# A ScalarE copy of the two convolution pieces, in a decoder trunk on one core

**Trace summary.** The page is one execution under the profiler, slowest core; times in us unless marked ns, Lnnn a source line. Parts: engine busy times, 40 slices in busy tenths (PEclk is TensorE's granted clock), DMA queues, the critical chain, the costliest instruction groups (busy, mean ns, idle before and its releaser), DMA issues.

```text
span 1575.5 us, 22870 instructions
## 1 busy us (share of the span) xinstructions
PE 1519.8 (96%) x7331; PEld 1262.0 (80%) x7331; DVE 1333.8 (85%) x1489; ACT 1112.5 (71%) x1394; POOL 35.6 (2%) x47
## 2 busy tenths in 40 slices
PE   5999999999999998999999999999999999999997
PEld 3888778888788876888888888888888888888875
DVE  6888778878656767999999999999999999999997
ACT  2566544444455756888888888888888888888875
POOL 1000000000000001000000000000000000000100
PEclk9999899999989999999999999999999999999999
DMA  9976789998635437999999999999999999999990
GB/s 359 392 254 216 230 307 324 331 334 319 211 108 161 148 107 206 391 396 392 395 393 368 394 380 366 395 379 370 394 379 365 395 379 370 395 359 377 398 383 28
DMA packets 214307, 506.00 MB, mean 321 GB/s; under 512 B 16962, under 2 KB 17220, under 8 KB 214244
## 3 DMA queue, kind: packets, MB, share of 16 engines
q1 hardware_dynamic: 207072, 485.55, 84.9%
q0 software_dynamic: 4224, 13.75, 2.4%
q10 hardware_dynamic: 2948, 5.90, 1.0%
HBM read 498.05 MB, written 7.09 MB: 321 GB/s over the span
## 4 chain that ended last, share of the span: by engine, by line
PE 88%; DVE 6%; ACT 3%; issue 1%; DMA 1%; SPq 0%; DVEq 0%; ACTq 0%
PE PS L1589 27%; PE PS L1591 27%; PE PS L1590 27%; PE PS L1594 4%; PE PS L1917 2%; DVE w_lo L976 2%; DMA raw<-in_ada_w 1%; DVE area L1067 1%; PE PS L1619 1%; ACT area L627 1%; DVE grow L1027 0%; DVE area L1027 0%; ACT w_hi L561 0%; PE PS L1994 0%; ACT xn L577 0%
## 5 line engine op out<-in xcount | busy, mean ns | idle before, releaser
L976 DVE TENSOR_TENSOR w_lo<-raw,w_hi 128x1024 fp32r<-128x1024 f32 x604 | 722.6, 1222 | 127.7 <-ACT w_hi L561 112.3
L561 ACT ACTIVATE w_hi<-raw 128x1024 fp32r<-128x1024 f32 x604 | 629.7, 1058 | 238.8 <-PE PS L1591 228.9
L1589 PE MATMUL PS<-w_hi,hT_hi 128*128 128x512 f32 x1280 | 506.2, 395 | 10.8 <-DVE area L1067 5.4
L1591 PE MATMUL PS<-w_hi,hT_lo 128*128 128x512 f32 x1280 | 500.4, 391 | 0.0
L1590 PE MATMUL PS<-w_lo,hT_hi 128*128 128x512 f32 x1280 | 500.3, 391 | 0.0
L1589 PEld LDWEIGHTS PS<-w_hi,hT_hi 128*128 128x128 f32 x1280 | 241.5, 189 | 63.4 <-DVE area L1067 6.1
L976 DVE TENSOR_TENSOR w_lo<-area,w_hi 128x1024 fp32r<-128x1024 f32 x224 | 266.6, 1222 | 22.3 <-ACT w_hi L561 17.4
L1591 PEld LDWEIGHTS PS<-w_hi,hT_lo 128*128 128x128 f32 x1280 | 241.2, 188 | 50.7
L1590 PEld LDWEIGHTS PS<-w_lo,hT_hi 128*128 128x128 f32 x1280 | 241.2, 188 | 49.4 <-issue 1.0
L561 ACT ACTIVATE w_hi<-area 128x1024 fp32r<-128x1024 f32 x224 | 233.2, 1060 | 32.7 <-PE PS L1591 32.4
L1589 PE MATMUL PS<-w_hi,sT_hi 128*128 128x512 f32 x560 | 223.3, 399 | 0.9 <-DVE sT_lo L1302 0.9
(11 more groups left out here) (232 smaller groups left out, 1032.2 us busy)
## 6 DMA issues: line engine op xcount, KB each, us to landing
raw<-in_moe_w SPq DMA_DIRECT2D x448, 512.0 KB, 6.1
area<-in_moe_w SPq DMA_DIRECT2D x224, 512.0 KB, 5.9
raw<-in_ada_w SPq DMA_DIRECT2D x96, 512.0 KB, 5.8
raw<-in_ffn_w SPq DMA_DIRECT2D x84, 512.0 KB, 5.2
raw<-in_w_in SPq DMA_DIRECT2D x56, 512.0 KB, 5.4
raw<-in_w_out SPq DMA_DIRECT2D x16, 512.0 KB, 3.5
ye_rows_dram<-area ACTq DMA_DIRECT2D x8, 512.0 KB, 6.7
grow<-in_ada_b POOLq DMA_DIRECT2D x4, 512.0 KB, 7.0
```

The source lines that it names most:

```text
L561: nc.scalar.activation(w_hi[:, w % SPLIT, :], src, ACT.Copy).then_inc(sem("hi_ready"), 1)
L976: nc.vector.tensor_tensor(w_lo[:, w % SPLIT, :], src, w_hi[:, w % SPLIT, :], ALU.subtract).then_inc(sem("raw_used"), 1)
L1589: nc.tensor.matmul(dst, a_hi, b_hi, start=start, stop=False, skip_group_check=True)
L1591: return nc.tensor.matmul(dst, a_lo, b_hi, start=False, stop=stop, skip_group_check=True)
```

**Old kernel.**

| what | us |
|---|---|
| median of 3 runs | 1576.1 (1573.59 to 1577.45) |
| profiled execution, its time | 1577.34 |
| its span | 1575.5 |
| PE busy | 1519.8 (96%) |
| DVE busy | 1333.8 (85%) |
| ACT busy | 1112.5 (71%) |
| PE idle before L1589 (w_hi,hT_hi 128x512), ended by DVE L1067 | 5.4, in 4 waits |
| L1067, the taps of VectorE, 48 instructions, median of one | 0.474 |
| L693, the first taps of ScalarE, 16 instructions, median of one | 0.563 |

**Task.**

```python
def causal_dwconv(x, w, b):
    S = x.shape[1]
    xp = jnp.pad(x, ((0, 0), (CONV_K - 1, 0), (0, 0)))
    y = b
    for j in range(CONV_K):
        y = y + xp[:, j:j + S] * w[j]
    return y

        proj = h @ w_in[i]
        aq, ak, av, mq, mk, mv, mo, mi, mf = jnp.split(proj, IN_SPLITS, axis=-1)
        a_out = diff_attention(aq, ak, av, lam, lam_init, dist_bias, attn_norm_g[i])
        qk = jax.nn.silu(causal_dwconv(jnp.concatenate([mq, mk], axis=-1), conv_w[i], conv_b[i]))
        mq_c, mk_c = jnp.split(qk, 2, axis=-1)
        h_t = mlstm_chunkwise(mq_c, mk_c, mv, mi + gate_b[i, 0], mf + gate_b[i, 1])
        y = mixed @ w_out[i]
```

**Patch.** ScalarE copies the two banks of mq, and later those of mk, to a new SBUF area `pre` (12288 to 13312 of `area`), waits for its own copy, and makes the first tap from it. VectorE's taps read `pre` too. TensorE waits for the copy (`piece_copied`) before it writes over the banks, no longer for the last tap (`conv_done`). `pre` is one piece large and lies over a row of gains that the gate rows read, so the copy of mq waits until these rows are taken, and that of mk until the last tap of mq is done.

```diff
+        pre = part(12288, H, S)
@@ first_tap(l, half), ScalarE
                 act.wait_ge(sem("w_used"), SPLIT_AT[("in", l, n), 3] + 1)
+
                 if l == 0:
                     act.wait_ge(sem("bias_stored"), 16)
+                if half == 0:
+                    act.wait_ge(sem("late_rows_taken" if l else "ada_taken"), 6)
+                else:
+                    act.wait_ge(sem("conv_done"), 2 * l + half)
+                b = 2 * (n % 2)
+                nc.scalar.activation(pre.rearrange("p (a f) n -> p a (f n)", a=2), PS[:, b:b + 2, :], ACT.Copy
+                                     ).then_inc(sem("piece_copied"), 1)
+                act.wait_ge(sem("piece_copied"), 2 * l + half + 1)
                 for j in range(4):
                     f = 4 * half + j
-                    ins = nc.scalar.activation(qk[:, f, :], PS[:, 2 * (n % 2) + j // 2, (j % 2) * S:(j % 2 + 1) * S], ACT.Identity,
+                    ins = nc.scalar.activation(qk[:, f, :], pre[:, j, :], ACT.Identity,
                                                bias=colT[:, 1, 96 + 8 * l + f:97 + 8 * l + f],
                                                scale=colT[:, 0, 64 + (4 * l + 3) * 8 + f:65 + (4 * l + 3) * 8 + f])
                 ins.then_inc(sem("tap_done"), 1)
@@ conv(l, half, tap), VectorE
-                    psv = PS[:, 2 * ((PIECE["mq"] + half) % 2) + j // 2, (j % 2) * S:(j % 2 + 1) * S]
                     wt = colT[:, 0, 64 + (4 * l + 3 - tap) * 8 + n:65 + (4 * l + 3 - tap) * 8 + n]
-                    ins = nc.vector.scalar_tensor_tensor(qk[:, n, tap:S], psv[:, 0:S - tap], wt, qk[:, n, tap:S],
+                    ins = nc.vector.scalar_tensor_tensor(qk[:, n, tap:S], pre[:, j, 0:S - tap], wt, qk[:, n, tap:S],
                                                          ALU.mult, ALU.add)
@@ piece_free(l, n), TensorE
                 if name in ("mq", "mk"):
-                    pe.wait_ge(sem("conv_done"), 2 * l + (name == "mk") + 1)
+                    pe.wait_ge(sem("piece_copied"), 2 * l + (name == "mk") + 1)
```

**Effect.** Run time stayed within half a per cent, up by 0.45%.

With the change the kernel took 1583.56 us (median of 7 runs, lowest 1580.96) against 1577.29 us (median of 7 runs) of the kernel before in the same comparison: a ratio of 1.0045, 95% interval 1.0035 to 1.0055. One of the seven executions took 2549.83 us at a mean granted clock of 0.559, and the ratio is of the six others, which lie between 1580.96 and 1586.45 us. The kernel became slower by about 7 us by that ratio (5.5 to 8.7 by its interval); the difference of the two medians is 6.3 us, and that of the profiled spans (1581.7 against 1575.5) 6.2.

What follows compares the result with a forecast made beforehand. The prediction took the chain TensorE waiting for VectorE, VectorE for ScalarE, as the bound; copies and buffer wait less freed waits gave 2.9 and 3.4 us, about +6.3, hence 1582 us, range 1577.5 to 1586.5.

Steps and rivals of the forecast that it cites:

- TensorE's waits are only partly gained: Mixer, in front of mo and mv: of 5.4 us waiting for last taps, only mo's 1.6 us counted as freed.
- the one foretold: Behind mv's start: TensorE would reach its wait for the last head's probabilities earlier and sit there, about 3.8 us.
- The copy's price: ScalarE's chain in each mixer: each 128x1024 copy from PSUM takes 1.1 us with its wait, 2.2 us a layer.
- a few tenths back: Taps in the mixers: reading SBUF instead of PSUM may give back a few tenths of a us.
- the sum: Both mixers: copies plus buffer wait minus freed waits, 2.9 us first layer, 3.4 second, together about +6.3 us.
- The wait of the one-piece area: ScalarE before mk's copy: waiting for mq's last tap costs 2.0 us in the first layer, 1.5 in the second.
- Nothing behind the mixer absorbed it: Stages after the mixer: they start from its end, so the whole growth of about 6.3 us reaches the total.
- the loss on ScalarE's side: ScalarE's chain in both mixers: copies 2.2 us a layer, waits for the one-piece buffer 2.0 and 1.5 us.

**Why the prediction was right, and where it was off.**

The forecast was 1582 us, about 6 us slower, and the kernel became slower by about 7 (1583.56 us, ratio 1.0045).

The main cause is that the change puts two things onto ScalarE's order ahead of work that TensorE and VectorE wait for. First, the copies of the two pieces: with these alone, on a buffer for each piece and with TensorE released by the last taps as before, the kernel took 1582.36 us, ratio 1.0033, and the two mixers together 6.0 us more, of which 1.5 are a fall of TensorE's clock in the profiled execution. Second, a wait: the SBUF area holds one piece, so the copy of mk must wait for VectorE's last tap on mq. Added alone to the kernel before, without any copy, that wait gave 1580.52 us, ratio 1.0026, and 3.8 us in the mixers. With copies and wait but without the earlier release of TensorE the kernel took 1585.96 us and the mixers 9.9 us more; the earlier release gives back 2.8, which leaves the 7.1 us of the change. With the earlier release and the copies but no wait it took 1579.98 us.

- **TensorE's waits are only partly gained.** The prediction counted 1.6 of the 5.4 us for which TensorE waited for the last taps. Put back, the waits made the mixers 2.8 us longer, 1.73 in the first layer (1.3 forecast) and 1.03 in the second (0.3 forecast). The direction held: those in front of piece mv mostly come back as another wait. The term was under-sized, by 1.2 us in these executions. The place was also not quite the one foretold: TensorE sat first for 3.0 us in each layer at ScalarE's copy of a head's transposed probabilities, and only then, for 0.5 us in the first layer and not at all in the second, at the combined probabilities of the last head.
- **The copy's price.** The prediction took 1.1 us for each. The copy took 1.02 us and 0.04 more passed until the first tap, so that held. But the first taps, four together, took 2.08 us from SBUF against 1.93 from PSUM, where a few tenths back had been expected: 1.2 us for each piece in all. By ScalarE's time alone this makes 2.4 us a layer, near the 2.2 of the sum. In the run with the copies alone the second layer grew by 2.0 us and the first by 4.0. Of these 4.0, 1.5 are TensorE at half clock behind a wait that the first copy had lengthened from 0.60 to 1.78 us: another kernel with the same program up to there kept its clock, and its second copy started that much sooner.
- **The wait of the one-piece area.** The prediction took 2.0 us for the first layer and 1.5 for the second from the starts and ends of the taps; alone it measured 2.14 and 1.68 us. This step held closely.
- **The clock was not in the sum.** In the second layer +3.4 us was forecast and the stretch grew by 4.15. Around a wait of 3.0 us, TensorE's granted clock went to 0.50 and stayed there until after 536 us, so that it took probabilities ready at 536.26 us only at 536.96. These 0.7 us are as much as the forecast missed by. The runs whose clock stayed up in that layer give an estimate near it, if the parts add: 1.68 for the wait and 2.01 for the copies less 0.59 for the earlier release is 3.1 us, which leaves about 1 us of the 4.15 for the clock. In the first layer the clock fell too, but there TensorE still had 0.47 us to wait for the same probabilities, and +2.96 us stands against +2.9. That the clock's fall is the cause of the 0.7 us is read from the trace; no run kept TensorE busy through that wait to take it away, and how much of the whole 7.1 us goes with the clock stays open.
- **Nothing behind the mixer absorbed it.** The two mixers' growth, 7.1 us, is the whole difference. That step held.

The sum of 6.3 us came within 1 us of what was measured, and in part that is luck. The mechanism held, but two of its sizes were too small, and they count with opposite signs: the early release (1.6 against 2.8 us) and the loss on ScalarE's side (4.4 for copies and 3.5 for waits, 7.9 together, against 9.9 with the clock's falls in it).

**What to carry to other kernels.**

A wait of the matrix engine that one shortens is worth only what the next wait behind it leaves; look one quarter further down before counting it. An engine that is busy 71% of the span can still be the chain in one stage: ask what stands behind the new instruction in that engine's order and who waits for it, and price a new buffer by the wait that its size asks for. Here a wait for a one-piece area cost 3.8 us without moving a byte. And a stretch read from one profiled execution can hold a fall of the clock, 1.5 us here, that another kernel with the same instructions up to that point did not have: look at the granted clock before taking a difference of this size for the price of an edit.

**What the runs showed of the hardware that was not expected.**

TensorE's clock fell to half after short waits, and not every time after the same one. After a wait of 1.78 us for the transposition of head 2 in the first layer it fell in the run with the copies alone, and not in the changed kernel after a wait of 1.78 us at the same place, nor after one of 1.79 us in the run with copies, early release and a buffer for each piece. It fell in the changed kernel around waits of 3.0 us. It stayed at 1.00 after one of 2.17 us in the second layer of the run with the copies alone, and through both stretches of the kernel before, where the longest wait was 2.14 us. There were six falls in the twelve stretches of the six kernels. In five of the six falls it cost 1.7 us of full-speed work (the shares missing from 1.00 in slices of 2 us, times 2 us), in the changed kernel's second layer 3.4. The Trainium skill ("TensorE: Matmul & The Clock Gate", section "What's actually happening") knows the same two levels and calls the point of change run-variable; the rows here agree, with 0.43 us from one matmul of 512 columns to the next at the granted clock of 0.50 and 0.23 at 1.00.

ScalarE was slower on SBUF than on PSUM with the same operation: four first taps of 128x256 took 2.08 us from SBUF and 1.93 from PSUM (medians of one, 0.587 and 0.563 us). VectorE's taps took the same from either (medians of 0.475 and 0.474 us), so the change gained them nothing.
